# Down projections of both feed-forward parts: 6 of 22 pairs of k-blocks per half computed as seven products of block sums, and residual transposes moved to the end of the half

## The edit

`DOWN_PAIRS` names six pairs of k-blocks in each half of each down projection that go through `fast_pair`: 21 matmuls where the two units took 24. For these pairs a unit holds two k-blocks by 512 columns. VectorE forms the sums of the weight blocks (`sums_of`), ScalarE and VectorE split them (`sums_high`, `sums_rest`), and the sums of the activation blocks are formed once for both halves (`chunk_forms`). Products shared by several output blocks gather in the four banks that the other half uses, and `down_ends` adds them to the residual after pair 17. The first half of the residual is transposed ahead of k-block 39 instead of 6, since the buffers of the sums lie where `hT` is. The tables of angles, formed in the first half of the first down projection before, are formed in its second half.

```diff
+    DOWN_PAIRS = (3, 6, 9, 12, 15, 17)
...
+        TH_d, TL_d = whole("TH_d", 16 * KB, [P, 4, BANK], F32R), whole("TL_d", 24 * KB, [P, 4, BANK], F32R)
+        sums_d = whole("sums_d", 24 * KB, [P, 4, BANK])
...
+        def left_blocks(K, k):
+
+            if K == KF:
+                return {39: (0,), 40: (1, 2), 41: (3,)}.get(k, ())
+            return {6: (0,), 8: (1,), 10: (2,), 12: (3,)}.get(k, ())
...  TensorE, down
-                        if half == 0 and k == 3:
+                        if half == 0 and k == 2:
                             last_turn()
                         if half == 0 and k % 4 == 0:
                             pe.wait_ge(ready, PRIMED + blocks + k // 4 + 1)
-                        if half == 1 and k == 6:
+                        if half == 1 and k == 0 and K == KF:
+                            pe.wait_ge(g1_out, r - 1 + 1)
+                        if half == 1 and k == (39 if K == KF else 6):
                             pe.wait_ge(res_ready, PRIMED + 4 * (r - 1) + 2)
+                            if K == KF:
+                                pe.wait_ge(g1_out, r - 1 + 2)
                             turn(res, LEFT, 0)
-                        wide_unit(u0 + half * K + k, k, k, hi, lo, 4 * half, UNIT, K)
+                        n, b0, b1 = u0 + half * K + k, 4 * half, 4 - 4 * half
+                        if not fast_down(K, k):
+                            wide_unit(n, k, k, hi, lo, b0, UNIT, K)
+                        elif k % 2 == 0:
+                            p, q = k // 2, DOWN_PAIRS.index(k // 2)
...
+                            if half == 0:
+                                pe.wait_ge(a_forms_ready, r // 2 * len(DOWN_PAIRS) + q + 1)
+                            forms = [(FH_d[q][:, a, :], FL_d[q][:, a, :]) for a in range(3)]
+                            forms.append((hi[:, k, P:S], lo[:, k, P:S]))
+                            fast_pair(n, k, p, hi, lo, forms, TH_d, TL_d, q == 0, q == len(DOWN_PAIRS) - 1,
+                                      b0, b0 + 1, b0 + 2, b1, fasts_down(r, half, k))
...  VectorE, new functions
+            def chunk_forms(f, i):
+
+                for count, q, p in down_forms(2 * f + 1, i):
+                    dve.wait_ge(a_raw, f * FFN_TURNS + i + 1)
+                    if q == 1:
+                        dve.wait_ge(unit_done, (U_DOWN1, U_DOWN2)[f])
+                    A11, A21, A12, A22 = (aR[:, 2 * p + k, t * P:(t + 1) * P] for k in range(2) for t in range(T))
+                    S1, S3, S2 = (forms_d[q][:, a, :] for a in range(3))
+                    chain(dve.tensor_tensor(S1, A21, A22, ALU.add))
+                    dve.tensor_tensor(S3, A11, A21, ALU.subtract)
+                    chain(dve.tensor_tensor(S2, S1, A11, ALU.subtract))
+                    dve.tensor_tensor(A21, A12, S2, ALU.subtract).then_inc(a_forms_raw, 1)
...
+            def down_ends(r, half, factor):
+
+
+                b1 = 4 - 4 * half
+                dve.wait_ge(fast_done, fasts_down(r, half, 2 * DOWN_PAIRS[-1]) + 1)
+                out = res[:, :, half * UNIT:(half + 1) * UNIT].rearrange("p t (c d) -> p t c d", c=2)
...
+                add(b1, out[:, 0, :, :], [P, 2, BANK])
+                chain(add(b1, out[:, 1, :, :], [P, 2, BANK]))
+                add(b1 + 1, out[:, 0, 1, :], [P, BANK])
+                chain(add(b1 + 1, out[:, 1, :, :], [P, 2, BANK]))
+                chain(add(b1 + 2, out[:, 1, :, :], [P, 2, BANK]))
+                add(b1 + 3, out[:, :, 1, :], [P, T, BANK]).then_inc(g1_out, 1)
...  VectorE, down
-                        ahead(u0 + half * K + k, k)
+                        n, target = u0 + half * K + k, k + SLOTS
+                        if fast_down(K, target) and target % 2:
+                            half_split(n + SLOTS, target)
+                            sums_rest(fasts_down(r, half, target), sums_d, TH_d, TL_d)
+                        else:
+                            ahead(n, k)
+                        if fast_down(K, target) and target % 2 == 0:
+                            sums_of(n + SLOTS + 1, target % SLOTS, fasts_down(r, half, target), sums_d, fast_done, 1)
                         if half == 0:
                             last_turn(k)
-                        if half == 0 and meanwhile:
+                        if half == 1 and meanwhile:
                             meanwhile(k)
-                        if half == 1 and k in (6, 8, 10, 12):
-                            rest(hTl, hTh, r * KD, PAIRS[r], LEFT[k // 2 - 3:k // 2 - 2], k // 2 - 3)
+                        if K == KF and k == 2 * DOWN_PAIRS[-1] + 1:
+                            down_ends(r, half, factor)
+                        if half == 1:
+                            for a in left_blocks(K, k):
+                                rest(hTl, hTh, r * KD, PAIRS[r], LEFT[a:a + 1], a)
```

More of the change, by code:

```diff
@@ L139, in hybrid_layer @@
         whole_x, forms = at("whole_x", 28 * KB, [P, 3, 2, S]), at("forms", 36 * KB, [P, 4, 3, P])
+        TH_d, TL_d = whole("TH_d", 16 * KB, [P, 4, BANK], F32R), whole("TL_d", 24 * KB, [P, 4, BANK], F32R)
+        sums_d = whole("sums_d", 24 * KB, [P, 4, BANK])
+        FH_d, FL_d, forms_d = [], [], []
+        for q in range(len(DOWN_PAIRS)):
+            place, where = (whole, 32 * KB + (q - 1) * 3 * KB) if q else (at, 97 * KB)
+            FH_d.append(place(f"FH_d{q}", where, [P, 3, P], F32R))
+            FL_d.append(place(f"FL_d{q}", where + 3 * KB // 2, [P, 3, P], F32R))
+            forms_d.append(place(f"forms_d{q}", where + 3 * KB // 2, [P, 3, P]))
         sg, gs = at("sg", 88 * KB, [P, T, BANK]), at("gs", 92 * KB, [P, T, BANK])
@@ L189, in hybrid_layer @@
             sem(n) for n in ("sig_ready", "am_ready", "a_turned", "a_raw", "ah_ready", "a_ready"))
-        forms_raw, forms_hi, forms_ready, sums_ready, TH_ready, TL_ready, fast_done, p1_out, g1_free, ends_ready, ups_out = (
+        forms_raw, forms_hi, forms_ready, sums_ready, TH_ready, TL_ready, fast_done, p1_out, g1_free, ends_ready, ups_out, a_forms_raw, a_forms_hi, a_forms_ready, g1_out = (
             sem(n) for n in ("forms_raw", "forms_hi", "forms_ready", "sums_ready", "TH_ready", "TL_ready", "fast_done",
-                             "p1_out", "g1_free", "ends_ready", "ups_out"))
+                             "p1_out", "g1_free", "ends_ready", "ups_out", "a_forms_raw", "a_forms_hi", "a_forms_ready", "g1_out"))
         res_ready = sem("res_ready")
@@ L227, in fast, with fast_down, fasts_down, down_forms @@
             return n < FFN_TURNS * FFN_BODY and m in FAST_TURNS and v // 2 in FAST_PAIRS
+        TURN_FASTS = len(FAST_TURNS) * len(FAST_PAIRS)
+        FASTS = TURN_FASTS + 2 * len(DOWN_PAIRS)
         def fasts(f, m, index=0):
-            return (f * len(FAST_TURNS) + m - 1) * len(FAST_PAIRS) + index
+            return f * FASTS + (m - 1) * len(FAST_PAIRS) + index
+        def fast_down(K, k):
+            return K == KF and k < K and k // 2 in DOWN_PAIRS
+        def fasts_down(r, half, k):
+            return (r // 2) * FASTS + TURN_FASTS + half * len(DOWN_PAIRS) + DOWN_PAIRS.index(k // 2)
+        def down_forms(r, c):
+            return [(r // 2 * len(DOWN_PAIRS) + q, q, p) for q, p in enumerate(DOWN_PAIRS) if p // 2 == c]
+        def left_blocks(K, k):
+            if K == KF:
+                return {39: (0,), 40: (1, 2), 41: (3,)}.get(k, ())
+            return {6: (0,), 8: (1,), 10: (2,), 12: (3,)}.get(k, ())
         def free_bank(m):
@@ L250, in _, with wide @@
         def _(sp):
-            def wide(n, j, w, k, c0, width=UNIT):
-                sp.wait_ge(lo_ready, n - (SLOTS - 1))
+            def wide(n, j, w, k, c0, width=UNIT, waits=1):
+                sp.wait_ge(lo_ready, n + waits - SLOTS)
                 sp.dma_start(raw[:, j % SLOTS, 0:width], w[0, k * P:(k + 1) * P, ds(c0, width)])\
@@ L305, in gate_up, with down @@
                         square(u0 + n, v, w, 2 * p, m * BANK, 2 if before >= 0 and fast(before) and before % 2 == 0 else 1)
+            def down(u0, w):
+                for half in range(2):
+                    for k in range(KF):
+                        n, c0 = u0 + half * KF + k, half * UNIT
+                        waits = 2 if k % 2 == 0 and k >= SLOTS and fast_down(KF, k - SLOTS) else 1
+                        if fast_down(KF, k):
+                            square(n, k, w, k // 2 * 2, c0 + k % 2 * BANK, waits)
+                        else:
+                            wide(n, k, w, k, c0, UNIT, waits)
             def projection(u0, c0):
@@ L313, in _ @@
             gate_up(U_GU1, w1_gate, w1_up, 0)
-            with sp.Fori(0, 2) as i:
-                for k in range(KF):
-                    wide(U_DOWN1 + i * KF + k, k, w1_down, k, i * UNIT)
+            down(U_DOWN1, w1_down)
             for k in range(KD):
@@ L350, in _ @@
             gate_up(U_GU2, w2_gate, w2_up, 1)
-            with sp.Fori(0, 2) as i:
-                for k in range(KF):
-                    wide(U_DOWN2 + i * KF + k, k, w2_down, k, i * UNIT)
```

(109 more changed lines are left out.)

## The program it belongs to

```python
def swiglu(h, wg, wu, wd):
    return (jax.nn.silu(h @ wg) * (h @ wu)) @ wd
...
x = x + 0.5 * swiglu(rmsnorm(x, g_ffn1[i]), w1_gate[i], w1_up[i], w1_down[i])
h = rmsnorm(x, g_mix[i])
proj = h @ w_in[i]
...                       # latent attention, dilated attention, gates
x = x + merged @ w_o[i]
x = x + 0.5 * swiglu(rmsnorm(x, g_ffn2[i]), w2_gate[i], w2_up[i], w2_down[i])
ple_gate = jax.nn.sigmoid(rmsnorm(x, g_ple[i]) @ w_ple_gate[i])
x = x + ple_gate * (p[i] @ w_ple_proj[i])
```

## Where the time went without the edit

| | before |
|---|---|
| median of three executions | 2440.89 us |
| profiled execution, its own time | 2439.7 us |
| its span in the profile | 2437.9 us |
| TensorE (PE) busy | 2427.8 us, 100% of the span, 11176 matmuls |
| weight loads (PEld) busy | 2019.7 us, 83% |
| VectorE (DVE) busy | 1627.9 us, 67% |
| ScalarE (ACT) busy | 1268.9 us, 52% |
| share of the chain that ended last | PE 99% |
| granted TensorE clock, mean of the core | 1.0 of full speed |
| time of DMA packets | 58.7% of 16 engines' span |

### Its profile

One profiled execution on the slowest core, in us unless ns is written; L12 is line 12 of the kernel. 1 busy time (PEld: TensorE's weight loads), 2 busy tenths in 40 slices (PEclk: granted clock), 3 DMA queues, 4 the chain that ended last, 5 costly groups with the idle time before them and its releaser, 6 DMA issues.

```text
span 2437.9 us, 29599 instructions
## 1 busy us (share of the span) xinstructions
PE 2427.8 (100%) x11176; PEld 2019.7 (83%) x11176; DVE 1627.9 (67%) x1932; ACT 1268.9 (52%) x1534; POOL 0.4 (0%) x5
## 2 busy tenths in 40 slices
PE   9999999999999999999999999999999999999999
PEld 7888888888888877888888888888888888888887
DVE  6889989664446665657655455558998987545455
ACT  6555555553445665454454444355555555544343
POOL 0000000000000000000000000000000000000000
PEclk9999999999999999999999999999999999999999
DMA  7665656666656554656644666556565656555554
GB/s 241 202 212 177 219 183 206 196 191 189 192 180 192 181 156 136 193 181 184 187 121 125 203 190 190 190 182 201 178 220 185 203 186 214 191 191 189 192 193 164
DMA packets 186092, 457.53 MB, mean 188 GB/s; under 512 B 14632, under 2 KB 16624, under 8 KB 185968
## 3 DMA queue, kind: packets, MB, share of 16 engines
q1 hardware_dynamic: 185520, 455.52, 58.7%
q10 hardware_dynamic: 448, 0.34, 0.0%
HBM read 453.70 MB, written 2.10 MB: 187 GB/s over the span
## 4 chain that ended last, share of the span: by engine, by line
PE 99%; DVE 0%; DMA 0%; ACT 0%; issue 0%; SPq 0%; ACTq 0%
PE ps L388 46%; PE ps L408 13%; PE ps L409 13%; PE ps L410 13%; PE ps L514 4%; PE ps L515 4%; PE ps L513 4%; PE ps L572 1%; PE ps L418 1%; PE ps L588 1%; PE ps L426 1%; PE ps L599 0%; PE ps L722 0%; DMA raw<-in_w_gate 0%; PE ps L834 0%; DVE wl L1251 0%
## 5 line engine op out<-in xcount | busy, mean ns | idle before, releaser
L1251 DVE TENSOR_TENSOR wl<-raw,wh 128x1024 fp32r<-128x1024 f32 x810 | 984.5, 1223 | 718.0 <-ACT wh L853 713.5
L853 ACT ACTIVATE wh<-raw 128x1024 fp32r<-128x1024 f32 x810 | 851.7, 1058 | 950.0 <-PE ps L388 551.7
L408 PE MATMUL ps<-wh,hT 128*128 128x512 f32 x1232 | 483.1, 392 | 2.5 <-DVE hT L1271 1.8
L410 PE MATMUL ps<-wh,hT 128*128 128x512 f32 x1232 | 479.7, 389 | 0.0
L409 PE MATMUL ps<-wl,hT 128*128 128x512 f32 x1232 | 479.5, 389 | 0.0
L388 PE MATMUL ps<-wh,hT 128*128 128x512 f32 (+1 forms) x1536 | 415.0, 388 | 1.2 <-DVE om L1465 1.0
L388 PEld LDWEIGHTS ps<-wh,hT 128*128 128x128 f32 x1536 | 283.5, 188 | 57.5 <-issue 1.2
L408 PEld LDWEIGHTS ps<-wh,hT 128*128 128x128 f32 x1232 | 231.4, 188 | 50.1 <-DVE hT L1271 2.0
L410 PEld LDWEIGHTS ps<-wh,hT 128*128 128x128 f32 x1232 | 231.3, 188 | 48.2
L409 PEld LDWEIGHTS ps<-wl,hT 128*128 128x128 f32 x1232 | 231.5, 188 | 46.6
L388 PE MATMUL ps<-wl,hT 128*128 128x512 f32 (+1 forms) x768 | 234.5, 387 | 0.0
(11 more groups left out here) (247 smaller groups left out, 2209.4 us busy)
## 6 DMA issues: line engine op xcount, KB each, us to landing
raw<-in_w_in SPq DMA_DIRECT2D x208, 512.0 KB, 3.7
raw<-in_w_gate SPq DMA_DIRECT2D x176, 512.0 KB, 3.6
raw<-in_w_up SPq DMA_DIRECT2D x176, 512.0 KB, 4.4
raw<-in_w_down SPq DMA_DIRECT2D x176, 512.0 KB, 4.4
raw<-in_w_o SPq DMA_DIRECT2D x32, 512.0 KB, 4.1
raw<-in_w_ple_gate SPq DMA_DIRECT2D x32, 512.0 KB, 4.1
raw<-in_w_br_mla SPq DMA_DIRECT2D x16, 512.0 KB, 4.8
raw<-in_w_br_dil SPq DMA_DIRECT2D x16, 512.0 KB, 3.9
```

The source lines that it names most:

```text
L408: pe.matmul(ps[:, b0 + t, :], xh, wh[:, s, c], start=first, stop=False)
L410: mm = pe.matmul(ps[:, b0 + t, :], xl, wh[:, s, c], start=False, stop=last)
L853: act.activation(wh[:, j % SLOTS, :], raw[:, j % SLOTS, :], ACT.Copy).then_inc(hi_ready, 1)
L1251: dve.tensor_tensor(wl[:, j % SLOTS, :], raw[:, j % SLOTS, :], wh[:, j % SLOTS, :].bitcast(F32), ALU.subtract).then_inc(lo_ready, 1)
```

## Expected

The prediction took TensorE to bound the kernel: 2440.9 us, less 16.3 us for 72 matmuls fewer, plus 0.5 us for waits, gave 2425.1 us, with a range of 2423.3 to 2430.0 us.

## On the chip

New time over old: 0.9971, so close to no change.

The changed kernel took 2433.25 us (median of seven runs, 2431.86 to 2434.93), the kernel before 2439.58 us in the same job (seven runs, 2439.14 to 2442.38). The ratio is 0.9971, with a 95% interval of 0.9960 to 0.9983: 6.3 us faster, about two fifths of the 15.8 us that were forecast. 2433.25 us lies above the range that was given, 2423.3 to 2430.0 us.

The account below looks back on a forecast made before the run.

Parts of the forecast that it names:

- the 15.8 us that were forecast: Whole kernel: 72 matmuls fewer at 0.2267 us each, less 0.5 us allowed for waits.
- the 16.3 us expected from 72 matmuls fewer: Down projections: 3 of 24 matmuls saved per fast pair, six pairs, two halves, two projections, at 0.2267 us each.
- TensorE sets the time: Gate-and-up and down: TensorE is busy for all of a gate-and-up stretch and a down half, at granted clock 1.00.
- VectorE's costs for a fast pair: Down: splits and sums take VectorE 6.95 us per fast pair, while TensorE takes 4.76 us for it.
- some 76% for the weights of the fast pairs: Down: one fast and two plain pairs hold 11.8 us of VectorE in 15.6 us.
- about 90% with the activations in the first half: First half of down: activation splits and small forms raise VectorE's share from 76% to about 90%, expected to fit.
- 0.5 us for all waits: Whole kernel: allowance of 0.5 us in all for waits that come to the surface.
- The lead of four slots: Down: the four slots give 10.9 us of lead, a reason to expect VectorE's work to fit.
- The strongest case named for the other side: Down: VectorE falls behind, TensorE waits about 0.8 us at each of 24 fast pairs; 2441 us with additions exposed.
- The additions onto the residual: After pair 17 in down: five VectorE additions of about 1.22 us and one of 0.69, 6.8 us.
- The margin of about 1 us: Down: 6.8 us of additions against 8.2 us of TensorE work on units 36 to 38 before the transposes wait.

## Afterwards

### Why the prediction was wrong

**The main cause.** In the first half of each of the two down projections TensorE has one long wait, 2.5 and 2.4 us, for the split of the weights of k-block 19, and its granted clock then stands at 0.50 for about 3.3 us. That pair of k-blocks, computed as seven products (a fast pair), took 9.57 and 8.93 us in place of 4.76, so 4.8 + 4.2 = 9.0 us of the 16.3 us expected from 72 matmuls fewer were given back. Behind the wait is the order of work in the queues of ScalarE and VectorE, each worked off in order. ScalarE stood up to 3.6 us at a small copy whose input, the sums of activation blocks, VectorE made late. The weight splits behind that copy came late in turn, and VectorE, the busier of the two, waited 1.4 to 1.7 us for them three times before that pair, 4.5 us in all in the first projection. With those sums made three k-blocks earlier, and nothing else changed, VectorE waited 0.2 us there, TensorE not at all in the down projections, and the kernel took 2423.77 us instead of 2433.25.

**What was right.** TensorE sets the time, and a matmul taken away is worth close to its 0.2267 us. With the wait gone, the kernel with only the activation sums earlier was 15.7 us faster than the kernel before, and the one with all work on the activations moved apart from the weight sums 15.9 us, against 72 x 0.2267 - 0.5 = 15.8 us forecast. VectorE's costs for a fast pair were right too (1.22 us for a split or sum of 1024 columns, 0.69 for 512). The Trainium skill, "VectorE: DVE Perf Modes", section "The TRN2 errata — SBUF-src ops pay a fixed extra latency per instruction", gives (N + 151)/0.96 ns for a float32 tensor_tensor, and 691 ns measured at 512 columns; by the formula 1024 columns take 1224 ns, an estimate. The traces agree, with 692 and 1218 to 1222 ns.

**The step that failed.** It was the step from VectorE's share of busy time to no wait: some 76% for the weights of the fast pairs, about 90% with the activations in the first half, "so I expect the work to fit", and 0.5 us for all waits. As a mean over the first half the 90% is right: VectorE is busy for 101.8 of 116 us (88%) in the kernel with the activation sums earlier, where nothing holds it up. But the work on the activations stands in the first 24 of the 44 k-blocks. In 45 us there, in the same kernel, it is 13.0 us or 29% of the time, where the forecast added 14 points for it, and VectorE is busy for 43.6 us in all, 97%. The lead of four slots was counted from TensorE alone, and the way from VectorE to ScalarE and back to VectorE was not walked. So near its limit VectorE could not make good the 4.5 us that it stood waiting for ScalarE. The work itself did fit: all of it, placed otherwise, ran with no wait in the down projections.

**The price of a wait.** The prediction priced a wait at its own length. In the first projection the gap from one matmul's start to the next was 2.9 us in place of 0.23, and another was 0.3 us too long soon after: 3.0 us. The pair lost 4.8 us, and most of the other 1.8 us, some 1.6, fell in the slow stretch at clock 0.50. The strongest case named for the other side, 0.8 us at each of 24 fast pairs, had the right engine and the wrong form: two long waits, both at the same pair of k-blocks, and none at the other 22. Its sum doesn't come out either: 24 x 0.8 us on 2440.9 - 16.3 is 2443.8 us before any addition is exposed, and not 2441.

**The additions onto the residual.** VectorE adds the shared products of the fast pairs onto the residual after the last fast pair, in six operations. They took 6.72 us, and 6.8 were forecast. The margin of about 1 us that was forecast between them and the late transposes was not there in the first projection. VectorE began the additions 1.7 us after the last fast pair and not at once, because a weight unit that had just landed was still to be split, and TensorE waited 0.24 us. That is a small part of the loss.

**What is left over.** The profiled execution of the changed kernel is 1.4 us behind the kernel before at 94 us, and its granted clock was 0.91 over the first 20 us, where the two kernels do the same work. The kernel with all work on the activations moved apart also had 0.91 there, the one with only the activation sums earlier 1.00. So the runs give no reason to count this as a cost of the change; what sets it is open.

### What to carry to other kernels

When a change adds work to two helper engines that feed each other, follow the exchange through both queues and not only the busy share, and take that share over the stretch where the work stands, not over a whole stage: a small copy that waits for a late input holds up every split behind it. Make such inputs well ahead of the place where the other queue asks for them. That alone was worth 9.5 us here (2433.25 to 2423.77), as much as moving all of the work on the activations apart from the weight sums (2423.57). If a wait only moves when one operation is moved, look further up for its source. With VectorE's splits of the activations put one k-block later, the wait for the weights of k-block 19 shrank to 0.95 us, one of 2.0 us came up at k-block 20, and the kernel still took 2432.68 us.

### What the runs showed of the hardware that was not expected

A wait of TensorE of about 2.5 us, in a stretch where it had been busy without a gap, was followed by about 3.3 us at a granted clock of 0.50, in which matmuls of 512 columns started 0.43 us apart. In one projection this began 1.5 to 2 us after the wait, in the other at once. With VectorE's splits of the activations one k-block later there were two shorter waits within 8 us in each projection. Behind those of 0.95 and 2.0 us in the first projection the clock fell (0.50 from 541 to 543 us), behind those of 0.75 and 2.0 us in the second it stayed at 1.00. In the two kernels with no wait there it was 1.00 over both projections. The fast pairs before the wait had also run at 1.00. So each fall here came behind a gap, not behind the denser helper work, but not every gap brought one. Two falls behind two waits of 2.4 and 2.5 us, and one behind two pairs of shorter ones, are too few for a rule.
